# Token tiles loaded one product earlier, their statistics on ScalarE, the last gate-up product behind four sums, and a reordered router stage

**Profiler page.** One profiled execution on the slowest core, in us unless ns is written; L12 is line 12 of the kernel. 1 busy time (PEld: TensorE's weight loads), 2 busy tenths in 40 slices (PEclk: granted clock), 3 DMA queues, 4 the chain that ended last, 5 costly groups with the idle time before them and its releaser, 6 DMA issues.

```text
span 828.2 us, 14809 instructions
## 1 busy us (share of the span) xinstructions
PE 725.9 (88%) x6414; PEld 428.5 (52%) x6414; DVE 362.8 (44%) x697; ACT 174.5 (21%) x391; POOL 93.6 (11%) x86
## 2 busy tenths in 40 slices
PE   6999999999998899779899943999999999999550
PEld 5777776777776677656445441334334334343220
DVE  1000259898567566347737367310001010012796
ACT  2322134433133333421400010011011110111111
POOL 0040000000000000023220001100000000003494
PEclk9999999999979999999999965999999999999865
DMA  5894211000250000000469404999999999998742
GB/s 189 290 366 142 61 52 51 25 1 2 92 152 17 4 4 4 3 2 2 71 265 419 177 14 178 343 392 421 426 415 416 426 425 419 428 408 290 281 165 102
DMA packets 35734, 164.34 MB, mean 198 GB/s; under 512 B 13509, under 2 KB 16069, under 8 KB 29269
## 3 DMA queue, kind: packets, MB, share of 16 engines
q1 hardware_dynamic: 27088, 132.68, 41.5%
q0 software_dynamic: 6192, 22.03, 7.2%
q10 hardware_dynamic: 2388, 8.68, 2.6%
HBM read 142.07 MB, written 21.35 MB: 197 GB/s over the span
## 4 chain that ended last, share of the span: by engine, by line
PE 75%; DVE 11%; DMA 5%; ACT 4%; issue 3%; POOL 2%; POOLq 0%; ACTq 0%; DVEq 0%
PE ps L1312 19%; PE ps L784 19%; PE ps L1335 8%; PE ps L1192 8%; DMA arena<-expert_rows,smalli 2%; PE ps L989 1%; PE ps L1298 1%; PE ps L803 1%; PE ps L1247 1%; DVE arena L1917 1%; PE ps L974 1%; POOL arena L655 1%; PE ps L858 1%; PE ps L1017 1%; PE ps L1009 1%
## 5 line engine op out<-in xcount | busy, mean ns | idle before, releaser
L1312 PE MATMUL ps<-arena 128*32 128x512 f32 (+2 forms) x896 | 170.2, 605 | 1.9 <-ACT arena L1644 1.9
L784 PE MATMUL ps<-arena 128*128 128x256 f32 (+1 forms) x640 | 163.7, 414 | 1.6 <-DVE arena L1735 1.6
L784 PEld LDWEIGHTS ps<-arena 128*128 128x128 f32 x640 | 120.8, 191 | 36.5 <-issue 1.9
L1312 PEld LDWEIGHTS ps<-arena 128*32 128x32 f32 (+2 forms) x896 | 59.5, 130 | 104.2 <-issue 101.7
L1335 PE MATMUL ps<-arena 128*32 128x512 f32 (+2 forms) x448 | 87.2, 600 | 0.7 <-ACT arena L1657 0.7
L2251 DVE TENSOR_TENSOR arena<-arena,ps 128x512 f32<-128x512 f32 x12 | 8.2, 686 | 146.4 <-PE ps L1312 146.4
L1192 PE MATMUL ps<-arena 128*128 128x512 f32 (+1 forms) x160 | 62.9, 594 | 0.0
L1335 PEld LDWEIGHTS ps<-arena 128*32 128x32 f32 (+2 forms) x448 | 29.3, 130 | 50.7 <-issue 49.6
L1192 PEld LDWEIGHTS ps<-arena 128*128 128x128 f32 (+1 forms) x160 | 26.0, 179 | 33.0 <-issue 32.4
L650 POOL DMA_INDIRECT arena<-x_rows,smalli x12 | 11.4, 946 | 268.6 <-PE ps L1298 185.0
L633 POOL TENSOR_TENSOR arena<-arena 128x512 f32<-128x512 f32 x4 | 5.0, 1261 | 324.1 <-ACT arena L1574 324.1
(11 more groups left out here) (376 smaller groups left out, 1017.9 us busy)
## 6 DMA issues: line engine op xcount, KB each, us to landing
arena<-in_w_gate SPq DMA_DIRECT2D x16, 2048.0 KB, 14.2
arena<-in_w_up SPq DMA_DIRECT2D x16, 2048.0 KB, 15.2
arena<-in_w_down SPq DMA_DIRECT2D x16, 2048.0 KB, 17.3
arena<-in_win SPq DMA_DIRECT2D x20, 512.0 KB, 3.7
expert_rows<-arena POOLq DMA_DIRECT2D x15, 512.0 KB, 11.8
expert_rows<-arena ACTq DMA_DIRECT2D x9, 512.0 KB, 10.7
arena<-in_wo SPq DMA_DIRECT2D x1, 4096.0 KB
arena<-in_x_prompt ACTq DMA_DIRECT2D x4, 512.0 KB, 6.8
```

Of the source, the lines that this page charges most:

```text
L784: ins = mm(ps[:, bank_of[part, ct], 0:n], ring[:, ct % RING, k, :], xT[:, k, lo:lo + n], start=k == 0, stop=k == KT - 1)
L1312: ins = mm(ps[lo:hi, bank, :], xgT[b % 2][:, k, lo:hi], W[x % PLACES][:, k, :], start=k == 0, stop=k == KT - 1)
```

**Old kernel.**

- median of 3 runs: 829.42 us (828.49 to 831.53)
- profiled execution: 830.33 us, span 828.2 us
- TensorE (PE) matmul busy: 725.9 us, 88%
- VectorE (DVE) busy: 362.8 us, 44%
- ScalarE (ACT) busy: 174.5 us, 21%
- GpSimd (POOL) busy: 93.6 us, 11%

**Reference program.**

```python
x = layer_norm(ALPHA * x + mixed, wt["ln1_g"][l], wt["ln1_b"][l])
ffn = routed_moe(x, wt["w_router"], wt["router_bias"], wt["w_gate"][l], wt["w_up"][l], wt["w_down"][l])
x = layer_norm(ALPHA * x + ffn, wt["ln2_g"][l], wt["ln2_b"][l])

def routed_moe(x, w_router, router_bias, w_gate, w_up, w_down):
    logits = jnp.einsum("btd,de->bte", x, w_router).astype(F32)
    probs = jax.nn.softmax(logits, -1)
    ...
    h = jax.nn.silu(jnp.einsum("btd,edf->btef", x, w_gate)) * jnp.einsum("btd,edf->btef", x, w_up)
    h = h * gates[..., None].astype(h.dtype)
    return jnp.einsum("btef,efd->btd", h, w_down).astype(x.dtype)
```

**Patch.** The token tiles are loaded when the gate product of block 10 is done, not also its up product, and lie in other buffers for that (`XB`, `ln2`). Their mean and variance are made on ScalarE (`spread`: a Copy and a Square that sum up along the row, with a Sqrt) instead of VectorE's bn_stats. ScalarE's `normed` and GpSimd's `finish_rows` go; `scale_rows` on VectorE normalizes the tile in two passes. `h_mul(11)` stands behind four sums and two scalings instead of three; the top tile is finished before the late one. In the router stage ScalarE copies both halves of tiles 0 to 3, the logits of these tiles lie side by side and are copied once, and TensorE does 20 and 18 transposes whose results nobody reads.

```diff
-        x1b = v3(o_rwkv + 2 * 4096, 5, D)
-        rows_ = [v2(o_rwkv + (8 + n if n < 7 else 17 + n) * D, D) for n in range(15)]
-        XB, YA, YB = (rows_[k::3] for k in range(3))
+        x1b = v3(o_rwkv + 9 * D, 5, D)
+        XB = [v2(o_rwkv + n * D, D) for n in (9, 10, 11, 24, 25)]
+        YA = [v2(o_rwkv + n * D, D) for n in (26, 12, 14, 28, 30)]
+        YB = [v2(o_rwkv + n * D, D) for n in (27, 13, 15, 29, 31)]
...
-        ln2 = [v2(u, D), v2(o_rwkv + 15 * D, D)]; u += D
+        ln2 = [v2(u, D), v2(o_rwkv + 8 * D, D)]; u += D
...
                 if b == NBLK - 2:
                     sp.wait_ge(sem("gate_ps"), b + 1)
-                    sp.wait_ge(sem("up_ps"), b + 1)
                     for i in range(5):
                         r = trows(i)
                         sp.dma_start(XB[i][0:r], x1d[i * P:i * P + r, :]).then_inc(sem("ld_rows2"), 16)
...
-            for i in (0, 1, 2, 4, 3):
+            for i in range(5):
                 store_rows(i)
...
-            def finish_rows(i):
-
-                x = XB[i][0:trows(i) if i < 5 else P]
-                r = x.shape[0]
-                pool.wait_ge(sem("ln2_norm"), POOLED.index(i) + 1)
-                T.link(pool.tensor_tensor(x, x, ln2[0][0:r], ALU.mult), "pool_step")
-                T.up(pool.tensor_tensor(x, x, ln2[1][0:r], ALU.add), "y_pool")
...
-            pool.wait_ge(sem("ld_norm"), 64)
-            finish_rows(0)
-            finish_rows(1)
             pool.wait_ge(sem("down_ps"), NBLK - 1)
             by_rows(XB[MID], x1d, list_i[:, 0:1], "late_in")
...
-            finish_rows(2)
-            finish_rows(3)
-            finish_rows(MID)
...
-            pool.wait_ge(sem("y_pool"), len(POOLED))
+            pool.wait_ge(sem("y_done"), 6)
+            scatter(TOP, top_i)
+            pool.wait_ge(sem("y_done"), 7)
             scatter(MID, list_i[:, 0:1])
-            pool.wait_ge(sem("y_done"), 2)
-            scatter(TOP, top_i)
...
+                if i:
+                    pe.wait_ge(sem("xt_act"), 5 + i)
                 for h in range(2):
-                    if i:
-                        pe.wait_ge(sem(("xt_act", "xt_dve")[h]), 5 + i)
...
                 pe.wait_ge(sem("xt_act"), 5 + i + 1)
-                pe.wait_ge(sem("xt_dve"), 5 + i + 1)
-                if i:
-                    pe.wait_ge(sem("lg_ev"), i)
+                if i == 4:
+                    pe.wait_ge(sem("xt_dve"), 6)
+                out = ps[:, 0, i * E:(i + 1) * E] if i < 4 else ps[0:r, 1, 0:E]
                 for k in range(KT):
-                    ins = mm(ps[0:r, 0, 0:E], x1T[:, k, 0:r], wr[:, k, :], start=k == 0, stop=k == KT - 1)
+                    ins = mm(out, x1T[:, k, 0:r], wr[:, k, :], start=k == 0, stop=k == KT - 1)
...
+            def keep_busy(n):
+
+                for _ in range(n):
+                    pe.transpose(ps[:, 7, 0:P], ident, ident)
+
...
+            keep_busy(20)
             pe.wait_ge(sem("chosen"), 2)
...
             ins.then_inc(sem("route_ps"), 1)
+
+
+            keep_busy(18)
...
-            def normed(i):
-
-                act.wait_ge(sem("ln2_scale"), POOLED.index(i) + 1)
+            def spread(i):
+
                 r = trows(i) if i < 5 else P
-                T.up(A(XB[i][0:r], XB[i][0:r], ACT.Identity, scale=lnst[0:r, i, 15:16], bias=lnst[0:r, i, 16:17]),
-                     "ln2_norm")
+                x, st = XB[i][0:r], lnst[0:r, i]
+                act.wait_ge(sem("ln2_var"), i + 1)
+                T.link(A(YA[i][0:r], x, ACT.Copy, accum_out=st[:, 0:1]), "ln2_step")
+                T.link(A(st[:, 12:13], st[:, 0:1], ACT.Copy, scale=-1.0 / D), "ln2_step")
+                T.link(A(YA[i][0:r], x, ACT.Square, bias=st[:, 12:13], accum_out=st[:, 1:2]), "ln2_step")
+                T.up(A(st[:, 14:15], st[:, 1:2], ACT.Sqrt, scale=1.0 / D, bias=ln_eps[0:r, 1:2]), "ln2_sd")
...
-                T.up(A(x1T[:, 0:4, 0:r], ps[:, 2, :].rearrange("p (k c) -> p k c", c=P)[:, :, 0:r], ACT.Copy),
-                     "xt_act")
+                T.up(A(x1T[:, 0:4 * n, 0:r],
+                       ps[:, 2:2 + n, :].rearrange("p h (k c) -> p (h k) c", c=P)[:, :, 0:r], ACT.Copy), "xt_act")
...
+            spread(0)
             silu(NBLK - 1)
-            root("ln2", 0)
-            root("ln2", 1)
-            normed(0)
+            spread(1)
             y_copy(NBLK - 2)
-            root("ln2", 2)
-            normed(1)
-            root("ln2", 3)
-            normed(2)
+            spread(2)
+            spread(3)
             h_copy(NBLK - 1)
-            normed(3)
-            root("ln2", 4)
-            root("ln2", MID)
-            normed(MID)
+            spread(4)
+            spread(MID)
             root("ln2", TOP)
...
                 norm(i, "ln1", ln1)
-                if i >= 1:
-                    x1t_copy(i - 1)
-                if i >= 2:
-                    lg_copy(i - 2)
-            lg_copy(3)
-            x1t_copy(4)
-            lg_copy(4)
+            dve.wait_ge(sem("logit_ps"), 4)
+            T.up(dve.tensor_copy(rt[:, 0:4, :], ps[:, 0, 0:4 * E].rearrange("p (i e) -> p i e", e=E)), "lg_ev")
+            dve.wait_ge(sem("xt_ps"), 20)
+            T.up(dve.tensor_copy(x1T[:, 4:8, 0:NS], ps[:, 3, :].rearrange("p (k c) -> p k c", c=P)[:, :, 0:NS]), "xt_dve")
+            dve.wait_ge(sem("logit_ps"), 5)
+            T.up(dve.tensor_copy(rt[0:NS, 4, :], ps[0:NS, 1, 0:E]), "lg_ev")
...
-                add_rows(XB[i][0:r], YA[i][0:r], YB[i][0:r], ga, gb, lnst[0:r, i])
+                T.up(add_rows(XB[i][0:r], YA[i][0:r], YB[i][0:r], ga, gb), "ln2_var")
...
-                T.link(dve.reciprocal(st[:, 15:16], st[:, 14:15]), "dve_step")
-                T.up(STT(st[:, 16:17], st[:, 12:13], -1.0, st[:, 15:16], ALU.mult, ALU.mult), "ln2_scale")
+                T.up(dve.reciprocal(st[:, 15:16], st[:, 14:15]), "dve_step")
+                T.link(STT(x, x, st[:, 12:13], ln2[0][0:r], ALU.add, ALU.mult), "dve_step")
+                T.up(STT(x, x, st[:, 15:16], ln2[1][0:r], ALU.mult, ALU.add), "y_done")
...
             scale_rows(0)
             sum_rows(2)
+            y_copy(NBLK - 2)
             scale_rows(1)
-            y_copy(NBLK - 2)
             sum_rows(3)
-            scale_rows(2)
             h_mul(NBLK - 1)
             sum_rows(4)
-            scale_rows(3)
-            dve.wait_ge(sem("ld_norm"), 64)
-            norm_rows(XB[4][0:NS], lnst[0:NS, 4], 5)
+            for i in range(2, 5):
+                scale_rows(i)
             top_base()
             sum_rows(MID)
+            top_rows()
             scale_rows(MID)
-            top_rows()
```

More of the change, by code:

```diff
@@ L57 @@
 MID, TOP = 5, 6
-POOLED = (0, 1, 2, 3, MID)
 BLOCKS = NBLK + OVER
@@ L577, in store_rows @@
                 r = trows(i)
[L578 to L581, removed]
+                sp.wait_ge(sem("y_done"), i + 1)
                 sp.dma_start(o_["y_rows"][i * P:i * P + r, :], XB[i][0:r]).then_inc(sem("out"), 16)
-            for i in (0, 1, 2, 4, 3):
+            for i in range(5):
                 store_rows(i)
@@ L587, in _ @@
             with sp.If(more > 0):
-                sp.wait_ge(sem("y_done"), 2)
+                sp.wait_ge(sem("y_done"), 7)
                 sp.wait_ge(sem("late_out"), 32)
@@ L605, in _ @@
                     r = trows(i)
-                    sp.wait_ge(sem("y_done"), 2 + i + 1)
+                    sp.wait_ge(sem("y_done"), 7 + i + 1)
                     sp.dma_start(o_["y_rows"][i * P:i * P + r, :], x1b[0:r, i, :]).then_inc(sem("out"), 16)
@@ L1614, in root @@
                 T.up(A(lnst[0:r, m, 14:15], lnst[0:r, m, 13:14], ACT.Sqrt, bias=eps), n + "_sd")
-            def normed(i):
-                act.wait_ge(sem("ln2_scale"), POOLED.index(i) + 1)
+            def spread(i):
                 r = trows(i) if i < 5 else P
-                T.up(A(XB[i][0:r], XB[i][0:r], ACT.Identity, scale=lnst[0:r, i, 15:16], bias=lnst[0:r, i, 16:17]),
-                     "ln2_norm")
+                x, st = XB[i][0:r], lnst[0:r, i]
[4 more added lines that the diff above has]
+                T.up(A(st[:, 14:15], st[:, 1:2], ACT.Sqrt, scale=1.0 / D, bias=ln_eps[0:r, 1:2]), "ln2_sd")
             def x1t_copy(i):
                 r = trows(i)
-                act.wait_ge(sem("xt_ps"), 10 + 2 * i + 1)
+                n = 2 if i < 4 else 1
+                act.wait_ge(sem("xt_ps"), 10 + 2 * i + n)
                 if i:
                     act.wait_ge(sem("logit_ps"), i)
-                T.up(A(x1T[:, 0:4, 0:r], ps[:, 2, :].rearrange("p (k c) -> p k c", c=P)[:, :, 0:r], ACT.Copy),
-                     "xt_act")
+                T.up(A(x1T[:, 0:4 * n, 0:r],
+                       ps[:, 2:2 + n, :].rearrange("p h (k c) -> p (h k) c", c=P)[:, :, 0:r], ACT.Copy), "xt_act")
             for i in range(5):
@@ L2041, in norm @@
                 T.up(STT(x, x, st[:, 15:16], lnp[0:r, 1, :], ALU.mult, ALU.add), "x1_ready")
[L2043 to L2054, removed]
             dve.wait_ge(sem("ld_norm"), 32)
@@ L2100, in _ @@
```

(23 more changed lines are left out.)

**After the run.** The edit saved 2.3% of the run time.

The changed kernel takes 811.35 us (median of four, 807.19 to 814.92) against 829.69 us for the kernel before on the same chip: ratio 0.977, 95% interval 0.9746 to 0.9794, so 18 us less by the medians and 19 by the ratio.

What follows compares the result with a forecast made beforehand. It took TensorE to bound the kernel up to the end of the last gate-up product, VectorE behind that. 829.4 less 6 (router stage) less 19 (tail) is about 804; it took 806 us for late gathers, range 799 to 815.

Steps and rivals of the forecast that it cites:

- VectorE sets the end, and GpSimd slows it: Behind the last gate-up product: VectorE bounds the kernel, its sums running at 3.24 us instead of 1.29 while GpSimd works beside it.
- The tail's length, 19 us saved: After the up product's end at 778: VectorE runs without a gap some 25 us to 803, end about 809, 19 us saved.
- The slower outcome that the prediction named: Tail: about 834 us if token tiles delay the last expert's weights and gathers come as late as now; slower given 0.03.
- TensorE's wait for the last gate-up product: Last block's turn: waits 11.39 us for VectorE's product of gate and up, starting at 789.4; product expected at about 778 instead.
- The router stage, 6 us: Router stage: 3 us from the fourth tile's logits plus 3 to 4 us around the first gathered tile's turn; 6 us subtracted.
- the fourth tile's logits: Router stage: with both halves copied on ScalarE, logits start about 2 us earlier at full clock; 3 us counted.
- the copy that the prediction names: Router stage: copy of the fourth tile's upper half waits on VectorE until 482.5, so its logits start at 483.4.
- From the first turned tile to the second: First gathered tile's turn: added transposes shorten idle time before it, clock up through the first gate product; 3 to 4 us.

**Why the prediction was right in direction and range, and where its sum was too large.**

The main cause of the 18 us: VectorE's work behind the gathered rows, which is the path to the end, became 16 us shorter. Each token tile takes a pair of gathered row tiles. From the sum with the second pair to the end of VectorE's last pass went 52.5 us before (768.74 to 821.22) and 36.5 after (765.43 to 801.92). Before, VectorE waited 4.2 us in it for gathered rows and for ScalarE; after, it waits nowhere. The first two lines are from before, the last two from after:

```profile
768.74 1.29 DVE L2261 SCALAR_TENSOR_TENSOR arena<-arena 128x1024 f32<-128x1024 f32 x1 [2.55 <-DMA arena<-expert_rows,smalli]
...
818.17 3.05 DVE L2274 SCALAR_TENSOR_TENSOR arena<-arena,lnst 128x1024 f32<-128x1024 f32 x1
...
765.43 1.29 DVE L2238 SCALAR_TENSOR_TENSOR arena<-arena 128x1024 f32<-128x1024 f32 x1 [5.71 <-DMA arena<-expert_rows,smalli]
...
800.63 1.29 DVE L2280 SCALAR_TENSOR_TENSOR arena<-arena,lnst 128x1024 f32<-128x1024 f32 x1
```

- 7.6 us of the 16 came from GpSimd's part of the second norm, which no longer runs beside VectorE. With that move alone the stretch is 44.9 us, although VectorE has ten more passes in it, and the kernel took 822.1 us instead of 831.0 (8.8 us by the medians, 10.2 by the ratio). With five idle GpSimd products put back beside VectorE the changed kernel rose from a ratio of 0.977 to 0.987, 8 us, while VectorE's passes went from 1.29 to 3.3 us.
- 8.4 us came from the statistics, which ScalarE makes. With these put back on VectorE the stretch is 44.9 us again. The kernel's time rose by less, 4.6 us by the ratios, whose intervals still touch; in the profiled execution the second pair had landed 4.5 us earlier, which hid as much of it.

Besides, the second pair's sum started 10.4 us ahead of the end of the last up product instead of 9.3, and 0.7 us less went from VectorE's last pass to the end: in all the 17.8 us by which the tail, from the end of that product to the end of the span, is shorter.

- **VectorE sets the end, and GpSimd slows it: right.** Behind the last up product eight two-tensor passes of before took 23.7 us that take 10.3 us alone. (SBUF is the core's on-chip memory; these passes read two tensors from it.) VectorE's busy time in the tail fell from 40.7 to 25.6 us, the tail from 50.2 to 32.4. The Trainium skill, "SBUF — State Buffer", "SBUF: two separate sides", calls the pair of ports that VectorE and GpSimd share "an exclusive lock, not a bandwidth split", and counts VectorE operations with two SBUF inputs among those that need it, against a GpSimd operation that reads SBUF, as here. The traces agree in the main: a VectorE pass of 1.29 us is recorded with 3.3 us beside GpSimd passes of 2.4 us, and beside a running GpSimd product of the kernel before, statistics, which read one SBUF tensor, stayed at 0.69 us. A pass of each in turn takes 3.2 to 3.3 us, though, where 1.29 and 2.36 one behind the other would be 3.65.
- **The tail's length, 19 us saved: nearly right (17.8), in part by luck.** The prediction had the product of gate and up start as the last up product ends; it started 3.0 us later, since the second pair landed only at 765.43 and four sums took VectorE until 778.8. From that product VectorE needed 23.2 us (778.74 to 801.92) where 25 were put, and from the last scatter's issue to the end 6.0 us where 6 were put. It ended at 808.2 where the sum, without the router's part, had 809. The slower outcome that the prediction named, with gathers as late as before, did not come: they took 10.0 us from issue to landing instead of 13.9.
- **What the parts are worth in time.** By the ratios: the move off GpSimd 10.2 us, the statistics 4.6, the token tiles asked for earlier 1.7 (not resolved by time, though the gathers took 13.7 us instead of 10.0 without it) and the router stage 0.2; together 17 of about 19 us. The parts were not taken off two at a time, and how they combine stays open.
- **TensorE's wait for the last gate-up product: listed as a bound, and it was none.** Moving that product ahead in the kernel before cut the wait from 11.39 to 5.29 us and the time stayed at a ratio of 1.000 (0.9984 to 1.0016). The last down product had ended near 801 and its rows were needed at 813. What held VectorE up then was the late rows (5.18 us), whose first gather GpSimd issued at 794.9, behind its own scalings. In the changed kernel that is at 778.9, but with the scalings moved off GpSimd alone it was still at 791.4, behind the store of the late rows: for that store VectorE makes a copy, at 784.8 in that kernel and at 773.1 in the changed one.
- **The router stage, 6 us: this step failed.** It was mis-sized in both halves. For the fourth tile's logits 3 us were put, from a start 2 us earlier and the upper clock. Measured from the first turn of the stage they end 1.2 us earlier (37.9 us before, 36.7 after), and their start moved not at all (34.3 and 34.4). (What TensorE waited for last before was VectorE's copy of the third tile's logits, right behind the copy that the prediction names.) ScalarE's copy of both halves takes 1.0 us against 0.6, TensorE waits 1.21 us instead of 0.34 for the first one, and then the granted clock fell in the middle of the next projection (32 products of 128x512). In the windows of the changed kernel (start:end, length, busy us of TensorE, its weight loads, VectorE, ScalarE and GpSimd, granted clock, DMA share, GB/s) it is 0.72 while TensorE is busy all the time. A clock of 1.00 is the level of 2.4 GHz, 0.50 that of 1.2 GHz, and what lies between is a window that saw both:

```profile
449.00:453.00 4.00, 2.79 (x21) 2.05 (x20) 3.02 (x5) 1.32 (x2) 0.00 (x0) 1.00 1.01 430
453.00:457.00 4.00, 4.00 (x19) 2.48 (x19) 2.44 (x3) 1.02 (x1) 0.00 (x0) 0.72 1.02 434
457.00:461.00 4.00, 4.00 (x9) 1.81 (x8) 0.00 (x0) 0.00 (x0) 0.00 (x0) 0.85 0.94 309
...
512.00:516.00 4.00, 3.10 (x19) 0.92 (x21) 3.22 (x14) 1.88 (x2) 0.94 (x1) 0.60 1.00 421
516.00:520.00 4.00, 4.00 (x40) 1.21 (x36) 3.46 (x22) 0.00 (x0) 0.00 (x0) 0.98 1.04 422
```

  That projection took 15.7 us instead of 14.0 in three of four profiled executions with this stage. In the fourth, that of the kernel with five idle GpSimd products in its tail, the clock did not fall there and the logits started 1.6 us earlier than before (32.7 us behind the first turn). But the clock over these logits was then 0.50 and they took 3.60 us instead of the 2.33 of the changed kernel; to the end of the last up product it came to 325.8 us against 326.1. So this fall of the clock is not what kept the 6 us away. The clock that the idle transposes were to hold came only in part: 0.60 around the start of the first gate product, full from about 516 (from 516 to 520 it was 0.58 in the kernel before, 0.51 with the old stage put back). From the first turned tile to the second went 17.4 us instead of 19.2: 1.8 us where 3 to 4 were put. Between the two halves 0.2 us went the other way: in all 2.8 us by the trace; with the router stage undone the kernel took 812.45 us, a ratio of 0.9773 against 0.977, so the time does not resolve the 2.8 us, and it excludes 6.

**What to carry to other kernels.**

When VectorE is the last engine on the path, work given to GpSimd to relieve it can cost more than it relieves: look in the timeline for one operation that shows two durations and see what runs beside the longer one. Before a wait of the busiest engine is put into a sum, find when its result is needed: taking 6 of its 11 us away gained nothing here, because the rows were wanted 12 us later. When several parts of a change shorten the same path, measure that path in the trace as well as the time: here each put-back kernel also differed in when its gathers landed, and the time alone gave the statistics half of what they take on the path. And a copy given to one engine as a whole makes the next step wait for all of it.

**What the runs showed of the hardware that was not expected.**

- A VectorE pass over two SBUF tensors that is held up by GpSimd shows the wait within its own duration (3.25 to 3.35 us for 1.29), so it looks busy and not waiting. GpSimd's own passes stretch too, to 3.2 us from 2.4.
- The granted clock fell to its lower level (means of 0.59 to 0.72 over 4 us, windows that saw both levels) while TensorE was busy all the time, after an idle stretch of 1.21 us among small transposes and logits; in one of four executions of the same instructions it did not fall, and the projection took 14.0 us.
- The second pair of gathered tiles landed 10.4 to 14.9 us before the end of the last up product in the four kernels that ask for the token tiles early: a spread of 4.5 us that hides or shows VectorE's work, and whose cause is open. In the four that ask later VectorE's sum with that pair started 8.6 to 9.7 us before it.
